# Strassen's identity for the down products of nine of eleven feed-forward pairs, with other passes for the up tiles

### What is the reference?

```python
D_MODEL = 1024; D_FF_2 = ((8 * D_MODEL // 3 + 127) // 128) * 128      # 2816

def swiglu(x, w_gate_up, w_down):
    g, u = jnp.split(x @ w_gate_up, 2, axis=-1)
    return (jax.nn.silu(g) * u) @ w_down

for i in range(DEPTH_2):                                               # 4 layers
    h = h + 0.5 * swiglu(rms_norm_2(h, norm_ffn1[i]), ffn1_w_gate_up[i], ffn1_w_down[i])
    ...                                                                # the mixer of layer i
    h = h + 0.5 * swiglu(rms_norm_2(h, norm_ffn2[i]), ffn2_w_gate_up[i], ffn2_w_down[i])
```

### What does the change do?

Take the hidden tile of a pair as A (two token blocks by two hidden blocks of 128) and the down chunk as B (two hidden blocks by two halves of 512 output columns). The eight block products of A B become seven products of sums of blocks, in the form of Strassen's identity that shares sums (four sums on each side). This is done for the first nine of the eleven pairs of an FFN; the last two keep the old `down`.

- TensorE: 7 x 3 products of 512 columns per pair instead of 24. Six of the seven accumulate over the nine pairs in banks of their own (`acc` 0 to 3, `tb` 0 and 1). The seventh shares `tb` 2 with the tiles, so VectorE adds it into the SBUF tensor `apart` in each turn.
- Gate and up tiles now share two banks, `tb` 2 and 3, one tile to a bank: the up tiles wait until the gate tiles are summed (`tile_free`). Gate tiles have the two passes as before, with 512 columns first, and ScalarE copies and VectorE adds per tile of 256 columns. Up tiles have three passes of 256 columns in one half of the bank, so there is nothing to add: ScalarE copies the tile out.
- VectorE makes four sums of blocks of the hidden tile (`f_eight`) and four of the raw down chunk (`mix`, 2048 columns), and the low parts of both; ScalarE makes their high parts (`hid_seven`, 896 columns; `mix_hi`, 2048 columns). The first quarter of the down chunk itself is not needed, so only 1536 columns of it are taken apart.
- After the ninth pair the seven results are copied out and joined (`join`) and added to `h` in four blocks (`give`), while the last two pairs go on; these start `acc` anew and are added by the old `residual`.
- The storage of the sums lies in `cat` and `big`; `keep_hi` of the mixers becomes a part of the new tensor `keep_mix`.

The diff, cut to its core:

```diff
-        keep_hi = sb("keep_hi", [P, 2, CAUSAL], f32r)
+        keep_mix = sb("keep_mix", [P, 1024], f32r)
+        SEVEN, TILED = PAIRS_B - 2, PAIRS_B - 1
+        WIDE_GATE, WIDE_UP = True, False
+        SEVEN_OF = [(A_12, "raw", B_21), (A_11, "raw", B_11), (S_4, "raw", B_22), (A_22, "mix", T_4),
+                    (S_1, "mix", T_1), (S_2, "mix", T_2), (S_3, "mix", T_3)]
+        SEVEN_BANK = [tb[:, 2, :], acc[:, 0, :], acc[:, 1, :], acc[:, 2, :], acc[:, 3, :], tb[:, 0, :], tb[:, 1, :]]
...
+        def seven_products(pe, f, c, t, i=0, first=False, last=False):
+            pe.wait_ge(lo_done, c + 1 + RAW * i)
+            for m, (a, of, b) in enumerate(SEVEN_OF):
+                if m == 0:
+                    tile_free(pe, f, t, False, 0, i)
+                if m == 3:
+                    pe.wait_ge(mixes_lo, SEVEN * f + 1 + t + 2 * i)
...
+                pe.matmul(SEVEN_BANK[m], a_hi, b_hi, start=first or m == 0, stop=False)
+                pe.matmul(SEVEN_BANK[m], a_lo, b_hi, start=False, stop=False)
+                ins = pe.matmul(SEVEN_BANK[m], a_hi, b_lo, start=False, stop=last or m == 0)
...
+        def tiles(pe, c, i, wide_, free):
+            pe.wait_ge(hi_done, c + 1 + RAW * i)
+            for u in range(2):
+                free(u)
+                for kt in range(KT):
+                    if wide_:
+                        up_high(pe, c, tile_bank(u), u, kt, kt == 0, False)
+                        continue
+                    for part in range(2):
+                        pe.matmul(tile_bank(u)[:, 0:SEQ], w_hi[:, s, at:at + P], xT[:, kt, part, :], ...)
...
+                for kt in range(KT):
+                    last = up_low(pe, c, tile_bank(u), u, kt, kt == KT - 1)
...
         def ffn_pe(pe, f, c, n):
-            up(pe, c + 1, UP_1)
+            up(pe, c + 1, UP_0)
+            def ups(t, i, first=False):
+                def gate_free(u):
+                    if first:
+                        if u and n == BRIDGE + 1:
+                            spread(pe, n, acc[:, 3, 0:SEQ])
+                    elif u == 0:
+                        pe.wait_ge(apart_out, SEVEN * f + t + 2 * i)
+                    else:
+                        tile_free(pe, f, t - 1, False, 1, i)
+                def up_free(u):
+                    tile_free(pe, f, t, True, u, i)
+                tiles(pe, c + 2 + 3 * t, i, WIDE_GATE, gate_free)
+                tiles(pe, c + 3 + 3 * t, i, WIDE_UP, up_free)
...
+            ups(0, 0, first=True)
+            products(0, 0, first=True)
+            ups(1, 0)
+            products(1, 0)
+            with pe.Fori(1, SEVEN // 2) as i:
+                for j in range(2):
+                    ups(j, i)
+                    products(j, i)
+            ups(0, i)
+            products(0, i, last=True)
+            ups(1, i)
+            pe.wait_ge(hid_l, PAIRS_B * f + SEVEN + 1)
+            pe.wait_ge(*when("parted", (f, 6)))
+            down(pe, c + 4 + 3 * SEVEN, 0, first=True)
+            pe.wait_ge(hid_l, PAIRS_B * f + PAIRS_B)
+            down(pe, c + CHUNKS_FFN - 1, 1, last=True, before_last=flip_lower(pe, n), by_tile=f == 2 * DEPTH_B - 1)
...
         def ffn_act(act, f, c, n):
+            def turn(t, i, first=False):
+                if first:
+                    tile(t, True, 0, i)
+                act.wait_ge(chunk_used, k - SPLIT + 1 + RAW * i)
+                act.activation(w_hi[:, k % SPLIT, 512:CH], raw[:, k % RAW, 512:CH], ACT.Copy).then_inc(hi_done, 1)
+                act.wait_ge(mixes, SEVEN * f + 1 + t + 2 * i)
+                act.activation(mix_hi, mix, ACT.Copy).then_inc(mixes_hi, 1)
+                tile(t, True, 1 if first else 0, i)
+                act.wait_ge(sums, SEVEN * f + 1 + t + 2 * i)
+                act.activation(hid_seven[0], f_seven, ACT.Copy).then_inc(hid_h, 1)
+                if not first:
+                    tile(t, True, 1, i)
+                split_hi(act, c, 2 + 3 * t + SPLIT, i)
+                gate(t + 1, i)
+                tile(t, False, 0, i)
+                tile(t, False, 1, i)
+                split_hi(act, c, 3 + 3 * t + SPLIT, i)
...
+            split_hi(act, c, 4 + SPLIT, i)
+            hidden_plain(SEVEN, 0)
+            for m in range(1, 4):
+                part_out(m)
+            tile(1, True, 0, i)
+            for m in range(4, 7):
+                part_out(m)
...
         def ffn_dve(dve, f, c, n):
+            def turn(t, i, first=False, last=False):
+                if first:
+                    tile(t, True, 0, i)
+                dve.wait_ge(hi_done, k + 1 + RAW * i)
+                dve.tensor_tensor(w_lo[:, s, 512:CH], raw[:, k % RAW, 512:CH], w_hi[:, s, 512:CH], ALU.subtract)...
+                dve.wait_ge(mixes_hi, SEVEN * f + 1 + t + 2 * i)
+                dve.tensor_tensor(keep_mix[:, :], mix[:, 0:1024], mix_hi[:, 0:1024], ALU.subtract)
+                tile(t, True, 1 if first else 0, i)
+                dve.tensor_tensor(mix_lo(T_2, s), mix[:, 1024:1536], mix_hi[:, 1024:1536], ALU.subtract)
+                dve.tensor_tensor(mix_lo(T_4, s), mix[:, 1536:2048], mix_hi[:, 1536:2048], ALU.subtract)...
+                if not first:
+                    tile(t, True, 1, i)
+                hidden_lo(t, i)
+                gate(t + 1, i)
+                split_lo(dve, c, 2 + 3 * t + SPLIT, i)
+                tile(t, False, 0, i)
+                if not last:
+                    first_mixes(t + 1, i)
+                tile(t, False, 1, i)
+                hidden(t + 1, i, seven=not last)
+                apart_add(t, i)
+                if not last:
+                    other_mixes(t + 1, i)
+                split_lo(dve, c, 3 + 3 * t + SPLIT, i)
+            first_mixes(0)
+            other_mixes(0)
+            sum_(0, f_sum, f_bg, up_part(None, 0, 0), gate_sum)
+            split_lo(dve, c, SPLIT)
+            sum_(1, f_up, f_bu, up_part(0, 0, 0), up_sum)
+            gate(0)
             hidden(0)
+            turn(0, 0, first=True)
             if n == BRIDGE + 1:
                 for t in range(TT):
                     dve.tensor_scalar(h[:, t, :], xn[:, t, :], first_rstd[:, t:t + 1], None, ALU.mult)
+            turn(1, 0)
...
+            turn(0, i, last=True)
+            split_lo(dve, c, 4 + SPLIT, i)
+            hidden_lo_plain(SEVEN, 0)
+            tile(1, True, 0, i)
+            dve.wait_ge(*when("parted", (f, 6)))
+            join("c11", p_2, p_1, p_2)
+            join("u2", p_6, p_1, p_6)
+            tile(1, True, 1, i)
+            gate(2, i)
...
+            split_lo(dve, c, 2 + 3 + SPLIT, i)
...
+            give(1, 1, "c11", p_2)
+            hidden(2, i, seven=False)
+            split_lo(dve, c, 3 + 3 + SPLIT, i)
+            hidden_lo_plain(SEVEN + 1, 1)
+            give(1, 0, "c12", p_3)
+            give(0, 1, "c21", p_4)
+            own("h", give(0, 0, "c22", p_5))
```

More of the change, by code:

```diff
@@ L151, in cut @@
             return v
-        f_act, f_hid, f_gate, f_up, f_bg, f_bu, f_sum = [cut(512 * i, 512) for i in range(7)]
+        f_act, f_hid, f_gate, f_up, f_bg, f_bu, f_sum = [cut(512 * i, 512) for i in (0, 1, 3, 4, 5, 6, 7)]
+        f_eight = cut(512, 8, P)
+        mix = cut(4096, CH)
+        parted = [cut(6144 + 512 * i, 512) for i in range(8)]
         def two(ap):
@@ new lines, in write, with mix_lo @@
+        SEVEN_BANK = [tb[:, 2, :], acc[:, 0, :], acc[:, 1, :], acc[:, 2, :], acc[:, 3, :], tb[:, 0, :], tb[:, 1, :]]
+        apart = parted[0]
+        hid_seven = [cat_flat[:, 7 * P * part:7 * P * (part + 1)] for part in range(2)]
+        f_seven = f_eight[:, 1:8, :].rearrange("p b t -> p (b t)")
+        mix_hi = cat_flat[:, CH:2 * CH]
+        def mix_lo(b, s):
+            if b in (T_1, T_3):
+                return keep_mix[:, 512 * b:512 * b + 512]
+            return (w_lo if b == T_2 else w_hi)[:, s, 0:512]
@@ new lines, in products @@
+            def products(t, i, first=False, last=False):
+                pe.wait_ge(hid_l, PAIRS_B * f + 1 + t + 2 * i)
+                seven_products(pe, f, c + 4 + 3 * t, t, i, first, last)
+            ups(0, 0, first=True)
+            pe.wait_ge(*when("rb", n))
+            products(0, 0, first=True)
+            ups(1, 0)
+            products(1, 0)
+            with pe.Fori(1, SEVEN // 2) as i:
+                for j in range(2):
+                    ups(j, i)
+                    products(j, i)
@@ L681, in ffn_act @@
             split_hi(act, c, SPLIT)
-            low_up(0, 1)
-            split_hi(act, c, 1 + SPLIT)
+            low(1, f_bu, up_part(0, 0, 1))
             spread_act(act, n, "ffn")
             gate(0)
-            hidden(0)
[L688 to L696, removed]
@@ new lines, in ffn_act @@
+            turn(0, 0, first=True)
+            turn(1, 0)
+            with act.Fori(1, SEVEN // 2) as i:
+                for j in range(2):
+                    turn(j, i)
+            i = SEVEN // 2
+            turn(0, i)
+            split_hi(act, c, 4 + SPLIT, i)
[6 more added lines that the diff above has]
```

(31 more changed lines are left out.)

238 lines of the change are left out of this document (152 added, 86 removed).

### Where does the old version spend its time?

One profiled execution on the slowest core, in us unless ns is written; L12 is line 12 of the kernel. 1 busy time (PEld: TensorE's weight loads), 2 busy tenths in 40 slices (PEclk: granted clock), 3 DMA queues, 4 the chain that ended last, 5 costly groups with the idle time before them and its releaser, 6 DMA issues.

```text
span 2571.3 us, 38155 instructions
## 1 busy us (share of the span) xinstructions
PE 2558.3 (99%) x14868; PEld 2226.7 (87%) x14868; DVE 1671.1 (65%) x1794; ACT 1399.0 (54%) x1673; POOL 95.2 (4%) x68
## 2 busy tenths in 40 slices
PE   9999999999999999999999999999999999999998
PEld 9888898888889988888898888888888888898887
DVE  7765687656666666666666766666766666665765
ACT  7644576446545664454466544545654454465544
POOL 4000000001000000000000000000000000000000
PEclk9999999999999999999999999999999999999999
DMA  7455444554555445555543555554345555543551
GB/s 293 146 198 196 167 156 180 189 188 175 210 183 181 146 148 189 186 183 194 193 156 127 197 191 185 185 191 180 130 158 196 182 180 194 190 157 118 193 195 66
DMA packets 63929, 454.37 MB, mean 177 GB/s; under 512 B 7136, under 2 KB 7392, under 8 KB 9424
## 3 DMA queue, kind: packets, MB, share of 16 engines
q1 hardware_dynamic: 62496, 449.34, 48.5%
q0 software_dynamic: 896, 3.05, 0.3%
q10 hardware_dynamic: 432, 0.48, 0.1%
HBM read 451.79 MB, written 1.05 MB: 176 GB/s over the span
## 4 chain that ended last, share of the span: by engine, by line
PE 97%; DVE 1%; ACT 1%; DMA 0%; issue 0%; SPq 0%; ACTq 0%; DVEq 0%
PE tb L522 28%; PE tb L527 15%; PE acc L306 10%; PE acc L307 10%; PE acc L308 10%; PE acc L272 3%; PE acc L274 2%; PE acc L275 2%; PE acc L522 1%; PE acc L949 1%; PE acc L951 1%; PE tb L341 1%; PE acc L950 1%; PE acc L1049 1%; PE acc L1050 1%; PE acc L1051 1%
## 5 line engine op out<-in xcount | busy, mean ns | idle before, releaser
L211 DVE TENSOR_TENSOR w_lo<-raw,w_hi 128x2048 fp32r<-128x2048 f32 x415 | 952.5, 2298 | 291.3 <-ACT w_hi L204 290.7
L204 ACT ACTIVATE w_hi<-raw 128x2048 fp32r<-128x2048 f32 x424 | 810.4, 1913 | 308.8 <-PE acc L308 275.1
L522 PE MATMUL tb<-xT,w_hi 128*128 128x512 f32 x3168 | 792.1, 392 | 0.0
L522 PEld LDWEIGHTS tb<-xT,w_hi 128*128 128x128 f32 x3168 | 576.4, 189 | 108.5 <-DVE big L717 0.3
L527 PEld LDWEIGHTS tb<-xT,w_lo 128*128 128x128 f32 x3168 | 432.1, 190 | 31.0
L527 PE MATMUL tb<-xT,w_lo 128*128 128x256 f32 x3168 | 441.7, 282 | 0.0
L306 PE MATMUL acc<-w_hi,cat 128*128 128x512 f32 x1024 | 402.6, 393 | 0.0
L307 PE MATMUL acc<-w_hi,cat 128*128 128x512 f32 x1024 | 399.8, 390 | 0.0
L308 PE MATMUL acc<-w_lo,cat 128*128 128x512 f32 x1024 | 398.7, 389 | 0.0
L308 PEld LDWEIGHTS acc<-w_lo,cat 128*128 128x128 f32 x1024 | 192.3, 188 | 41.1
L306 PEld LDWEIGHTS acc<-w_hi,cat 128*128 128x128 f32 x1024 | 192.7, 188 | 38.8 <-DVE cat L728 2.7
(11 more groups left out here) (364 smaller groups left out, 2985.1 us busy)
## 6 DMA issues: line engine op xcount, KB each, us to landing
raw<-in_stream SPq DMA_DIRECT2D x425, 1024.0 KB, 4.8
h<-in_x SPq DMA_DIRECT2D x4, 256.0 KB, 5.2
raw<-in_stream SPq DMA_DIRECT2D x2, 512.0 KB, 6.4
xn<-in_gates POOLq DMA_DIRECT2D x2, 512.0 KB, 6.7
gain<-in_gains POOLq DMA_DIRECT2D x2, 512.0 KB, 5.3
cst<-in_consts SPq DMA_DIRECT2D x1, 768.0 KB, 16.3
big<-in_pT POOLq DMA_DIRECT2D x2, 256.0 KB, 5.5
out<-xn SPq DMA_DIRECT2D x1, 512.0 KB, 2.7
```

Source lines behind the costliest of these rows:

```text
L204: act.activation(w_hi[:, k % SPLIT, :], raw[:, k % RAW, :], ACT.Copy).then_inc(hi_done, 1)
L211: dve.tensor_tensor(w_lo[:, k % SPLIT, :], raw[:, k % RAW, :], w_hi[:, k % SPLIT, :], ALU.subtract).then_inc(lo_done, 1)
L522: return pe.matmul(bank, w_hi[:, c % SPLIT, at:at + P], xT[:, kt, :, :].rearrange("p a t -> p (a t)"), start=first, stop=last)
```

### How long did it take before?

| what | value |
|---|---|
| median of 3 runs | 2573.09 us (2572.96 to 2573.12) |
| the profiled execution's own time | 2573.08 us |
| its span, first to last instruction | 2571.3 us |
| mean granted TensorE clock | 0.999 |
| an FFN, for example | the second one lies between 929.9 and 1115.2 us |

### Did it help?

The kernel needs nearly the same time, 0.47% more.

The changed kernel takes **2584.97 us** (five runs, 2584.79 to 2585.78) against 2573.01 us for the kernel before in the same rounds: ratio 1.0047, 95% interval 1.0032 to 1.0062, so it is slower. The forecast was 2578.0 us, range 2552 to 2602. The profiled runs differ by 11.7 us (2584.79 against 2573.08).

The account below looks back on a forecast made before the run. TensorE was taken as the bound (busy 99%, 97% of the chain). From 2573.08 us, −35.4 for TensorE's gain, +35.4 for stops at FFN starts and +5 at FFN ends gave 2578 us, range 2552 to 2602.

Parts of the forecast that it names:

- What TensorE gains: All FFNs: fewer products save 49.0 us, three-pass up tiles cost 13.6; net 35.4 us less, a turn of 16.10 us.
- The waits that the sum costed at nothing: TensorE's queue: some ten new waits per turn for seven, taken as free when already met; upper bound 26 us.
- Steady turns: Pair loop: VectorE needs 15.3 us of TensorE's 16.1, so no cost to TensorE, with 0.4 us to spare at two places.
- That rival: Steady turns: VectorE becomes the bound at about 16.3 us a turn, 2598 us in all; chance 0.20.
- Starts: Start of each FFN: TensorE stops for VectorE's gate sums, 9.3 us in the first, 26.1 in the other seven, 35.4 together.
- The rival of cheaper starts: FFN starts: short VectorE instructions cost less than assumed, so stops are mostly hidden; 2563 or 2552 us; chance 0.22.
- Ends: End of seven FFNs: last down products wait about 0.7 us for the low part of hidden, 5 us in all.
- Full-length hold: VectorE: rival that each instruction holds the next for its full length, turn 16.6 us, 2630 us in all; chance 0.06.

Follow-up runs that it names:

- Run 3: Changed kernel with its up tiles in two passes like the gate tiles, so VectorE has two more sums per turn: 2640.87 us.
- run 9: Changed kernel with the end of run 7, Silu ahead of ScalarE's first tile copy, up tile 0 copied before the next Silu, VectorE's sums earlier in four turns: 2560.56 us.
- run 10: Kernel of run 9 with VectorE's copy or sum of the bank apart ahead of the next hidden tiles in the first four turns: 2550.85 us.
- run 7: Changed kernel with each FFN's end reordered: last pair's hidden ahead of the later joins, last low-part subtract behind the additions: 2579.15 us.
- run 6: Changed kernel, order only: ScalarE copies the first gate tile ahead of the Silu, VectorE sums gate tiles earlier in the first two turns: 2593.50 us.
- run 1: Changed kernel with the first full low-part subtract of each FFN moved from VectorE to GpSimd: 2602.20 us.
- run 2: Changed kernel with each FFN's last full low-part subtract moved behind the low part of the last pair's hidden tiles: 2628.33 us.
- run 5: Changed kernel with GpSimd doing the first of VectorE's two full low-part subtracts in six turns of each FFN: 2652.85 us.

### Why the forecast came out as it did

- **What TensorE gains: mis-sized.** The sum had −49.0 + 13.6 = −35.4 us and a turn of 16.10 us. It measured 16.17: 0.04 us more in the products (4.83 us for 21, 0.230 each, not 0.228), 0.02 us in the up tiles (half of it a slip: the earlier trace rows give 8.63 / 72 = 0.1199, the sum used 0.1197) and 0.01 us in the gate tiles. That is 16.61 − 16.17 = 0.44 us a turn: 72 × 0.44 − 8 × 0.17 = 30 us. These 5 us are most of the 7 us missing. The waits that the sum costed at nothing may be the 0.002 us more per product; no run separates that.
- **Steady turns: right.** Hidden was put at 0.65 us after TensorE's next block could start, and starts 0.71 us after (1182.62 to 1183.33); the spare of 0.4 us is 0.49, though VectorE's turn is 16.17 − 0.49 = 15.7 us and not 15.3. Run 3, which adds 0.67 us to VectorE, makes it the bound. That rival was near, but did not hold.
- **Starts: right in size.** An FFN's cost without its turns' gain gives the stops: in the first 6.24 + (9 × 0.44 − 0.17) − 0.73 = 9.3 us, as forecast; in the third 0.64 + 3.79 − 0.73 = 3.7 against 3.5. All eight: 11.7 + 30 − 5 = 37 against 35.4. The mechanism fits too: VectorE's chain, summed to 27.5 us, takes 27.9 in the third FFN, from 1132.76 to the second turn's up tile at 1160.62, with no idle time between hidden and that turn's sum. (1153.0 less 1149.58 is 3.4 us; the 3.5 was rounded up.) Runs 9 and 10 show that the chain's order causes the stops: 28 us came back without removing an instruction (18.6 from run 7 to run 9, 9.7 by run 10's one move). Two parts were not foreseen, the products' wait behind the Silu and the half-clock stretches at three starts. Both lie within the chain: in all eight FFNs TensorE stands once more at the second turn's up tile until VectorE's sum. So its idle time at the starts is only 23.9 + 3.5 = 27.4 us; the rest of the 37, a figure by subtraction, is time in which it works more slowly. The rival of cheaper starts fell.
- **Ends: right.** Seven stops of 0.57 us idle, 5 us forecast; run 7 gives 5.8 us back.
- **Full-length hold: it fell,** as the forecast had it: independent instructions still overlap (L863 of 0.29 us starts at 1140.92, L864 0.21 us later). The section of the Trainium skill that the forecast names ("VectorE: DVE Perf Modes", The DRAIN you can't avoid) adds that a next op that is not held starts earlier. The forecast left that out, so the trace doesn't contradict the page as it says.

The sign followed from the account itself: 30 us of gain against 37 + 5 of stops. The identity is worth its price; the order around it wasn't yet.

### What carries over to other kernels?

When work moves from the engine that sets the time to one with room, price the places where that room is missing (starts, ends) apart from the steady turn, and walk every queue there, ScalarE's too: a copy behind a Silu cost as much as the chain's own stops (2.75 us in run 6). A shorter chain needs its order redone before it is judged: here the same instructions took 2585 or 2551 us. Before giving work to an idle engine, look in a trace at what it holds on the others (runs 1, 2 and 5).

### What did the runs show of the hardware?

- GpSimd's subtract held VectorE instructions with two SBUF inputs to its own end (0.68 became 4.99 us in run 1, 0.75 became 5.02 in run 2), and L508, with a PSUM input, not at all (0.75 us in the changed kernel). Six turns of it in each FFN cost 68 us in place of a gain.
- TensorE's granted clock fell to 0.50 at three starts of the changed kernel: behind a stop of 5.9 us, and behind idle of 1.81 and 2.63 us in the second and sixth FFN; in the fourth and eighth, idle of 1.79 and 1.82 us left it at 1.00. In run 6 the same idle of 2.75 us lowered it in the third FFN and not in the second. So the length of a stop alone did not decide it; what did stays open.
